# Squares merged on VectorE and the norm's factor by Ln and Exp, in a three-block transformer kernel

**Trace summary.** One profiled execution on the slowest core, in us unless ns is written; L12 is line 12 of the kernel. 1 busy time (PEld: TensorE's weight loads), 2 busy tenths in 40 slices (PEclk: granted clock), 3 DMA queues, 4 the chain that ended last, 5 costly groups with the idle time before them and its releaser, 6 DMA issues.

```text
span 1517.1 us, 20980 instructions
## 1 busy us (share of the span) xinstructions
PE 1443.8 (95%) x8510; PEld 1049.2 (69%) x8510; DVE 781.3 (51%) x1398; ACT 518.7 (34%) x1038; POOL 80.4 (5%) x78
## 2 busy tenths in 40 slices
PE   5999999999999999999999999999999999989987
PEld 3566878878788699878899997898344444343433
DVE  1336875777775797665556676596221212111113
ACT  2324222222444445554544566763111111101102
POOL 0201000000020143000100000010000000000000
PEclk9999999999999999999999999999999999999999
DMA  8783655555453433103556556439999999999995
GB/s 345 287 358 135 235 194 208 225 204 209 167 194 125 167 112 112 56 29 112 222 197 241 189 181 250 168 111 412 384 426 426 426 426 426 427 426 426 426 427 205
DMA packets 55285, 390.48 MB, mean 257 GB/s; under 512 B 6144, under 2 KB 6416, under 8 KB 9232
## 3 DMA queue, kind: packets, MB, share of 16 engines
q1 hardware_dynamic: 54608, 387.72, 64.5%
q10 hardware_dynamic: 576, 1.36, 0.2%
HBM read 388.01 MB, written 1.05 MB: 256 GB/s over the span
## 4 chain that ended last, share of the span: by engine, by line
PE 76%; DMA 15%; DVE 4%; ACT 3%; issue 2%; SPq 0%; DVEq 0%; ACTq 0%
PE twin L843 48%; DMA ring<-in_wblk 14%; PE twin L1435 12%; PE twin L774 2%; PE twin L754 2%; PE twin L1302 2%; PE twin L1420 1%; PE twin L1498 1%; PE twin L1120 1%; PE twin L1056 1%; PE twin L854 1%; DVE rst L2231 1%; PE twin L1080 1%; DVE wlo L2162 1%; DMA xnat<-in_xnat 1%
## 5 line engine op out<-in xcount | busy, mean ns | idle before, releaser
L2162 DVE TENSOR_TENSOR wlo<-ring,whi 128x512 fp32r<-128x512 f32 (+1 forms) x396 | 260.1, 706 | 129.0 <-ACT whi L1609 126.2
L1609 ACT ACTIVATE whi<-ring 128x512 fp32r<-128x512 f32 (+1 forms) x408 | 225.1, 612 | 179.2 <-PE twin L843 130.4
L843 PE MATMUL twin<-Hh,whi 128*128 128x256 f32 (+1 forms) x848 | 279.7, 330 | 3.6 <-DVE Hl L2240 2.1
L843 PE MATMUL twin<-Hl,whi 128*128 128x256 f32 (+1 forms) x848 | 277.5, 327 | 0.0
L843 PE MATMUL twin<-Hh,wlo 128*128 128x256 f32 (+1 forms) x848 | 277.4, 327 | 0.0
L1435 PE MATMUL twin<-ring,xg 128*64 128x512 f32 x896 | 229.3, 596 | 12.4 <-DMA ring<-in_wblk 10.1
L843 PEld LDWEIGHTS twin<-Hh,whi 128*128 128x128 f32 x848 | 161.5, 190 | 22.2 <-issue 7.2
L843 PE MATMUL twin<-hsp,whi 128*128 128x512 f32 (+1 forms) x704 | 173.0, 338 | 0.9 <-DVE hsp L2325 0.9
L843 PEld LDWEIGHTS twin<-Hh,wlo 128*128 128x128 f32 x848 | 161.4, 190 | 14.0
L843 PEld LDWEIGHTS twin<-Hl,whi 128*128 128x128 f32 x848 | 161.4, 190 | 13.7 <-issue 0.2
L1435 PEld LDWEIGHTS twin<-ring,xg 128*64 128x64 f32 x896 | 72.3, 137 | 123.5 <-issue 119.7
(11 more groups left out here) (368 smaller groups left out, 2063.7 us busy)
## 6 DMA issues: line engine op xcount, KB each, us to landing
ring<-in_wblk SPq DMA_DIRECT2D x337, 1024.0 KB, 9.4
small<-in_wblk SPq DMA_DIRECT2D x11, 1024.0 KB, 25.7
tmp<-in_wblk SPq DMA_DIRECT2D x10, 1024.0 KB, 26.2
ring<-in_wblk SPq DMA_DIRECT2D x10, 512.0 KB, 19.9
xnat<-in_xnat SPq DMA_DIRECT2D x4, 512.0 KB, 6.9
xT<-in_xin SPq DMA_DIRECT2D x1, 2048.0 KB, 11.7
tmp<-in_wblk SPq DMA_DIRECT2D x2, 512.0 KB, 19.8
small<-in_small SPq DMA_DIRECT2D x1, 738.0 KB, 7.6
```

Source lines behind the costliest of these rows:

```text
L843: t = e.matmul(out, a, b, start=start and n == 0, stop=stop and n == 2)
L1609: e.activation(hi, w, ACT.Copy).then_inc(*s_hi.up(m, h))
L2162: e.tensor_tensor(lo, w, hi.bitcast(F32), ALU.subtract).then_inc(*s_lov.up(m, h))
```

**Old kernel.**

- median of 3 runs: 1519.93 us (1518.14 to 1521.9)
- the profiled execution: 1519.03 us, span 1517.1 us
- PE, PEld busy: 1443.8 us (95%), 1049.2 us (69%)
- DVE, ACT, POOL busy: 781.3 us (51%), 518.7 us (34%), 80.4 us (5%)
- granted TensorE clock: 0.993 of full
- chain that ended last: PE 76%, DMA 15%, DVE 4%, ACT 3%, issue 2%
- four chunks of a norm's sum on TensorE (8 records): 3.70 us at 512 columns, 1.99 us at 256

**Task.**

```python
def rms_norm(x, gain):
    y = x * rsqrt(mean(x * x, axis=-1, keepdims=True) + 1e-6)
    return y * gain
def modulate(h, shift, scale):
    return h * (1.0 + scale) + shift
def swiglu(h, w_in, w_out):
    gate, up = split(h @ w_in, 2)
    return (silu(gate) * up) @ w_out
for i in range(2):
    sh1, sc1, g1, sh2, sc2, g2 = split(silu(c) @ w_ada[i] + b_ada[i], 6)
    x = x + g1 * mixer(modulate(rms_norm(x, gain[i, 0]), sh1, sc1))
    x = x + g2 * swiglu(modulate(rms_norm(x, gain[i, 1]), sh2, sc2), w_in[i], w_out[i])
    # the context tokens likewise, in the first block only
...
# third block: recurrence and linear attention, then 32 experts, top 2, and a final norm
```

**Modification.** Norms 1 to 4 no longer sum eight chunks on TensorE: VectorE adds most of the squares into chunk 0, and TensorE takes that, one to three single chunks, and chunk 7. No sum is taken in the middle of a stage any more. The factor is exp(-0.5 ln(mean + eps)), two activations, with their table set loaded ahead; the reciprocal goes. GpSimd writes no low parts. Of modulation blocks, six more are weighed on VectorE instead of multiplied on TensorE, and fewer `warm` products are made. In the feed-forwards the first tile's two products of the high part stand ahead of those of the low part, and the orders of the first products differ. The last output block of layer 1 goes by output chunk. The gains are formed earlier.

```diff
@@ -23,6 +23,7 @@
...
+LN_EXP = "natural_log_exp_and_others"
...
@@ -78,26 +79,15 @@
...
-POOL_ALL = [BLK["fin", 0, 1], BLK["din", DIN[1]], BLK["fin", 1, 1]]
-
-
-def pool_quarters(m):
-    return (0, 1, 2, 3) if m in POOL_ALL else ()
-
-
-def dve_quarters(m):
-    return () if m in POOL_ALL else (0, 1, 2, 3)
-
...
-WEIGHED = {(0, 3 + i): (("fin", 0, 4 * i + 4), 4 * i + 3) for i in range(5)}
+WEIGHED = {(0, 2 + i): (("fin", 0, 3 * i + 3), 3 * i + 2) for i in range(6)}
+WEIGHED.update({(1, 1 + i): (("fin", 0, 2 * i + 19), 2 * i + 18) for i in range(2)})
 WEIGHED.update({(1, 3 + i): (("fout", 0, j // 6, j % 6), (j, kk)) for i, (j, kk) in enumerate(((3, 1), (4, 1), (6, 1), (7, 1), (8, 1)))})
-WEIGHED.update({(2, 4 + i): (("fin", 1, 4 * i + 8), 4 * i + 8) for i in range(4)})
-PE_ROWS = {n: range(8) if n < 3 else range(3) if n < 8 else range(4) for n in (0, 1, 2, 6, 7, 8)}
+WEIGHED.update({(2, 1 + i): (("fin", 1, 2 * i + 4), 2 * i + 4) for i in range(7)})
+PE_ROWS = {n: range(8) if n < 3 else range(2) if n == 6 else range(1) for n in (0, 1, 2, 6, 7, 8)}
...
-    for _after, _s, _ks in ((("din", DIN[1]), 0, range(3)), (("fin", 1, 1), 1, range(3)), (("win", WIN[0]), 2, range(4))):
+    for _after, _s, _ks in ((("din", DIN[1]), 0, range(2)), (("fin", 1, 1), 1, range(1)), (("win", WIN[0]), 2, range(1))):
...
-FIRST_PAIRS = [(0, 0), (0, 1), (0, 2), (1, 0), (0, 3), (0, 4), (1, 1), (0, 5), (0, 6), (1, 2), (0, 7)] + [(1, k) for k in range(3, KC)]
-FIRST_UNITS = [x for k in range(KC) for x in [(0, k)] + [(1, k // 2), (2, k // 2)] * (k % 2 and k < 7)] + [(u, k) for k in range(3, KC) for u in (1, 2)]
+FIRST_PAIRS = [(0, 0), (1, 0), (0, 1), (1, 1), (0, 2), (0, 3), (1, 2), (0, 4), (0, 5), (0, 6), (0, 7)] + [(1, k) for k in range(3, KC)]
+FIRST_UNITS = [(u, k) for k in range(4) for u in range(3)] + [(0, 4), (0, 5), (1, 4), (2, 4), (0, 6), (1, 5), (0, 7), (2, 5)] + [(u, k) for k in (6, 7) for u in (1, 2)]
...
@@ -332,6 +322,8 @@
         NORM_A[6, 0] = col("gfin", 0, 8)
         NORM_DST = (None, FH[0], AH, FH[1], XH, hM, hM)
         SUM_BANK = (None, 5, 3, 5, 3, 5, 4)
+        ACT_SQUARES = (None, (0, 2, 4, 6), (0, 2, 4, 5, 6), (0, 2, 4, 6), (0, 2, 4, 5, 6))
+        MERGED = (None, range(7), range(4), range(6), range(6))
 
 
 
...
@@ -798,13 +787,20 @@
...
-            def sums(r, cs=range(KC)):
-                pe_sums(e, r, cs)
+            def sums(r):
+                n = NORM_N[r]
+                e.wait_ge(*s_sqm.at(r))
+                e.matmul(bank[SUM_BANK[r]][:, 0:n], ones, NORM_SQ[r][:, 0, 0:n], start=True, stop=False)
+                for c in range(MERGED[r][-1] + 1, KC - 1):
+                    e.wait_ge(*s_sqa.at(r, c))
+                    e.matmul(bank[SUM_BANK[r]][:, 0:n], ones, NORM_SQ[r][:, c, 0:n], start=False, stop=False)
+                e.wait_ge(*s_sql.at(r))
+                e.matmul(bank[SUM_BANK[r]][:, 0:n], ones, NORM_SQ[r][:, KC - 1, 0:n], start=False, stop=True).then_inc(*s_sum.up(r))
 
...
@@ -906,20 +898,27 @@
                     ada_rows(*MODS[c])
                 if c == 1:
                     ada_cols(1)
-                if c == 6:
-                    sums(1, range(4))
             ada_cols(2)
-            sums(1, range(4, KC))
-            warm(6, 7)
+            sums(1)
+            warm(3, 7)
+
+            def first_products(layer, ws, x):
+                n, r, last = FN[layer], 2 * layer + 1, len(NORM_STREAMS[2 * layer + 1]) - 1
+                e.wait_ge(*s_nh.at(r, 0, last))
+                for m in range(2):
+                    for i in range(2):
+                        e.matmul(bank[m][:, 0:n], ws[i][:, 0, m * P:(m + 1) * P], x[0][:, 0, 0:n], start=i == 0, stop=False)
+                e.wait_ge(*s_nl.at(r, 0, last))
+                for m in range(2):
+                    e.matmul(bank[m][:, 0:n], ws[0][:, 0, m * P:(m + 1) * P], x[1][:, 0, 0:n], start=False, stop=False)
 
             def ffn(layer, around, after_chunk, after_block):
                 n = FN[layer]
                 H, hsp = FH[layer], FHSP[layer]
                 last = len(NORM_STREAMS[2 * layer + 1]) - 1
-                around(0)
                 if layer:
-                    sums(3, range(4, KC))
-                around(1)
+                    sums(3)
+                around()
 
                 first = [parts(("fin", layer, 0), KC), None]
                 for what, k in FIRST_PAIRS:
@@ -927,6 +926,9 @@
                         first[what] = parts(("fin", layer, what), KC)
                     if k % 2 == 0:
                         low_quarter(("fin", layer, what), k // 2)
+                    if (what, k) == (0, 0):
+                        first_products(layer, first[0], H)
+                        continue
                     if what == 0:
                         e.wait_ge(*s_nl.at(2 * layer + 1, k, last))
                     for m in range(2):
...
@@ -1122,11 +1132,9 @@
                     if k == KC - 1:
                         t.then_inc(*s_wmm.up(*tag, pr))
 
+            sums(2)
             ada_rows(6, range(2))
-            sums(2, range(4, KC))
-            ada_rows(6, range(2, 3))
             last_sum(6)
-            warm(4, 6)
             first_units()
             for u in range(3, 12):
                 unit(u)
@@ -1168,25 +1176,17 @@
...
-                if c == 6:
-                    sums(3, range(4))
                 attention_out(c, range(KC))
...
-            def around(x):
-                ada_rows(7, range(2, 3) if x else range(2))
-                if x:
-                    last_sum(7)
-                    warm(2, 6)
+            def around():
+                ada_rows(7, range(1))
+                last_sum(7)
 
             def after_chunk(p, m):
                 if m and p == 9:
                     ada_cols(7)
 
-            def after_block(j):
-                if j == 10:
-                    sums(4, range(4))
-
-            ffn(1, around, after_chunk, after_block)
+            ffn(1, around, after_chunk, lambda j: None)
...
@@ -1306,11 +1306,9 @@
                 if ks[-1] == KC - 1:
                     t.then_inc(*s_wmm.up("wout", b))
 
-            ada_rows(8, range(2))
-            sums(4, range(4, KC))
-            ada_rows(8, range(2, 4))
+            sums(4)
+            ada_rows(8, range(1))
             last_sum(8)
-            warm(1, 2)
...
@@ -1626,7 +1624,9 @@
             def root(r):
                 n = NORM_N[r]
                 e.wait_ge(*s_sum.at(r))
-                e.activation(rst[:, 0, 0:n], bank[SUM_BANK[r]][:, 0:n], ACT.Sqrt, bias=eps, scale=1.0 / D).then_inc(*s_root.up(r))
+                e.activation(rst[:, 0, 0:n], bank[SUM_BANK[r]][:, 0:n], ACT.Ln, bias=eps, scale=1.0 / D).then_inc(*own_a.up())
+                e.wait_ge(*own_a.now())
+                e.activation(rst[:, 0, 0:n], rst[:, 0, 0:n], ACT.Exp, scale=-0.5).then_inc(*s_root.up(r))
...
@@ -1713,7 +1714,8 @@
 
                 if layer:
                     squares(3, ready, (6,))
-                split(4 * (BLK["fin", layer, 1] + 1))
+                e.preload_act_table_set(LN_EXP)
+                split(4 * BLK["fin", layer, 1] + (2 if layer else 4))
                 root(2 * layer + 1)
                 high(2 * layer + 1)
                 after_norm()
@@ -1758,8 +1760,9 @@
 
 
             split(4 * (BLK["din", DIN[0]] + 1))
-            e.wait_ge(*s_wmm.at("fend", 0, 1, 3))
-            squares(2, lambda c: e.wait_ge(*s_fx.at(0, c, 1)), (4, 6))
+            e.wait_ge(*s_hpl.at(0, 1, 7))
+            e.preload_act_table_set(LN_EXP)
+            squares(2, lambda c: e.wait_ge(*s_fx.at(0, c, 1)), (4, 5, 6))
             split(4 * (BLK["din", DIN[1]] + 1))
             root(2)
             high(2)
...
@@ -2065,22 +2069,9 @@
...
-            def split(upto):
-                while at[0] < min(upto, len(SPLIT)):
-                    m = at[0]
-                    at[0] += 1
-                    for h in pool_quarters(m):
-                        w, hi, lo = quarter(m, h)
-                        e.wait_ge(*s_hi.at(m, h))
-                        e.tensor_tensor(lo, w, hi.bitcast(F32), ALU.subtract).then_inc(*s_log.up(m, h))
-
...
@@ -2199,15 +2176,26 @@
...
                 n = NORM_N[r]
                 ready(c)
-                e.tensor_tensor(NORM_SQ[r][:, c, 0:n], xT[:, c, 0:n], xT[:, c, 0:n], ALU.mult).then_inc(*s_sqv.up(r, c))
+                t = e.tensor_tensor(NORM_SQ[r][:, c, 0:n], xT[:, c, 0:n], xT[:, c, 0:n], ALU.mult)
+                t.then_inc(*(s_sqv.up(r, c) if c < KC - 1 else s_sql.up(r)))
+
+            def merge(r, cs):
+                n, sq = NORM_N[r], NORM_SQ[r]
+                for c in cs:
+                    e.wait_ge(*(s_sqa if c in ACT_SQUARES[r] else s_sqv).at(r, c))
+                    if c == 1:
+                        e.wait_ge(*s_sqa.at(r, 0))
+                    else:
+                        e.wait_ge(*own_v.now())
```

(119 more changed lines are left out.)

47 lines of the change are left out of this document (11 added, 36 removed).

**Outcome.** The kernel now needs 1.5% less time.

| | before | after |
|---|---|---|
| median, five runs each | 1519.93 us (1518.14 to 1521.9) | 1497.36 us (1495.05 to 1499.16) |
| ratio | | 0.9848, 95% interval 0.9833 to 0.9863 |
| profiled execution, its span | 1519.03 us, 1517.1 us | 1499.16 us, 1497.4 us |
| PE, DVE, ACT, POOL busy | 1443.8, 781.3, 518.7, 80.4 us | 1418.9, 797.9, 519.8, 68.1 us |
| PE waiting for a low part of a weight, in all | 2.5 us | 2.0 us |

The kernel became 22.6 us faster; 25 us was forecast. The execution that was profiled after is the slowest of its five, so the two traces lie only 19.7 us apart.

What follows compares the result with a forecast made beforehand. TensorE was taken to bound the kernel up to the experts, with each norm's chain deciding when products begin. Gains of 11.4, 8.8, 5 and 1.5 us, 26.7 in all, less 2 us gave about 25 us: 1495 us, range 1488 to 1505.

Steps and rivals of the forecast that it cites:

- TensorE is the bound and the expert stage shifts whole: Up to the experts TensorE is busy 95% of the span; an earlier start should shift the expert stage, near 426 GB/s, whole.
- A second activation in place of the reciprocal, 8.8 us at five norms: Between root and first scaling: saves 2.6 us at norms 1 and 2, about 1.2 us at norms 3, 4 and last.
- The early sums, 11.4 us: Sums inside full TensorE work go: 3.7 us each for norms 1 and 2, 1.99 us each for norms 3 and 4.
- The shorter late sums, 5 us: Later sums shrink from four chunks to one, or to three or four, ending 1 to 1.5 us earlier at four norms.
- High parts first, 1.5 us at norms 1 and 3: Where the first product stood 1.3 to 1.6 us behind for the low part: about 0.7 us saved at two norms.
- The extra work of VectorE, a loss of 2 us: Added quarters, merges and weighings cost about 1 us at norm 1 and 1 us in feed-forward waits for low parts.
- the danger of 33 us: First feed-forward: TensorE waits for low parts at 44 blocks, 0.75 us each, giving 1528 us; slower by over 0.3%: 2%.
- The six weighings, priced only as a burden: Six weighings counted among VectorE's added work, most of it lying where VectorE is half idle; no gain of their own claimed.

**Why the prediction was right in total, and where its parts were not.**

**The measured time is 22.6 us lower, mainly for two reasons of about equal size: the sums in mid-stage are gone, and the gaps that the norms leave between the stages became shorter.** The four early sums were 11.2 us by the length of their records before. The gap from the last product of a stage to the first of the next went from 11.8 to 7.5 us at norm 1, from 12.2 to 7.9 at norm 2, from 8.1 to 5.6 at norm 3 and from 7.9 to 8.2 at norm 4, 10.7 us in all. Of these, 7.9 us are the factor made by two activations instead of a root and a reciprocal (from the root to the first scaled chunk 4.1 us became 1.5 at norms 1 and 2, and 2.3 became 1.0 at norms 3 and 4), 0.7 us the sums that end earlier, and 2.2 us the shorter way from the first scaled chunk to the first product. Read at one record that both kernels make, the changed kernel gained about 8.1, 7.8, 3.9 and 1.8 us at norms 1 to 4 and 4.2 us in the third block behind them. It gave back 4.8 us behind norm 2, and 0.9 us ahead of norm 1, where its trace has half clock at 75.4 us and the one before has none.

Two causes were priced by themselves. With root and reciprocal put back the kernel took 1513.9 us, and 1510.2 us when the old filler (products of constants ahead of the first products) was put back as well, against 1497.4 us: 12.9 to 16.6 us. With products of the length of the early sums put back it took 1503.2 us: 5.8 us. These prices, and that of the modulation blocks below, add up to more than the gain, so they overlap and cannot be added.

*TensorE is the bound and the expert stage shifts whole.* Right: the changed kernel stood 20.2 us ahead of before at the first expert and 20.1 us at the last, with the transfers at 425 to 427 GB/s in nearly every slice of that stage on both sides.

*A second activation in place of the reciprocal, 8.8 us at five norms.* Right in mechanism, and in size at four of them: with the filler in place the reciprocal cost 2.7, 2.7, 1.6 and 1.2 us at norms 1 to 4, 8.2 us. At the last norm the first scaled chunk stands 1.3 us nearer to its root, but little of that reaches the end: from that root to the end of the kernel it is 9.1 to 9.2 us in the three traces with the reciprocal and 8.8 to 9.4 us in the five without. The last store of the output lands 0.9 to 1.6 us later behind the first scaled chunk in these five; why, no run shows. Two things were missed. Without the old filler the reciprocal's length becomes idle time of TensorE, 3.3 us at norm 1, and half clock follows there: 5.3 us lost instead of 2.7. And the root's table set mattered beyond the norm: the third block's Exp and Ln share the new set, five table loads of 1.28 us go from ScalarE, and a wait of TensorE for ScalarE there fell from 2.88 us in all three kernels with the reciprocal to 1.60 us in all five without. That is 1.3 us in every trace, and another 1.7 us where half clock had followed the longer wait, as it did before. The sum of the prediction has no term for this.

*The early sums, 11.4 us.* Three of the four terms hold where the products were put back (3.2, 3.5 and 1.7 us). The fourth, 2.0 us at norm 4, was not seen there: TensorE waits 2.6 us for the merged squares, and extra work ahead of it costs nothing. It is the shortfall of the late sum at norm 4 (next step), seen from the other side. The timed difference, 5.8 us, is smaller than the three because the trace with the products back lacks two stretches of half clock behind norm 2 that the changed kernel's has, 2.4 us.

*The shorter late sums, 5 us.* This step failed, in size and in its reason. From the end of the stage's products to the root it is 5.0 us before and 4.4 after at norm 1, 5.5 and 4.3 at norm 2, 3.8 and 3.3 at norm 3, but 3.8 and 5.4 us at norm 4: 0.7 us in all. At norm 2 the late sum did not shrink, it grew from four matmuls to five (3.7 to 4.4 us); it ends earlier because two modulation blocks, 1.9 us, that stood ahead of it now stand behind it. And fewer matmuls do not bring the sum forward at norm 4, where the merges on VectorE stand behind four low parts of a weight and three residual additions and end 2.5 us behind the stage's last product; half clock then stretched the three matmuls by another 1.0 us.

*High parts first, 1.5 us at norms 1 and 3.* From first scaled chunk to first product 2.6 us became 1.6 at norm 1, and 2.0 became 1.2 at norm 3: 1.7 us, right by the traces; no run undid it alone.

*The extra work of VectorE, a loss of 2 us, and the danger of 33 us.* Of the 2 us, 0.8 us came, and the danger did not: TensorE's waits for low parts of weights went from 2.5 to 2.0 us, and the 0.8 us were lost in the first feed-forward, of which 0.65 us were not lost where the six weighings were taken off VectorE. (The merges are 19, where the prediction counted 21.) Instead 4.8 us were lost where nothing had been foreseen: the new order of the attention's first products finishes the first of them later, the transposes waited 3.1 us for GpSimd's rotation, and half clock followed, 1.7 us. With the old order the wait went, 2.0 us of other waits came, and 2.2 us of the loss came back in the trace. The same 3.1 us wait had no half clock behind it in the kernel with products of the early sums' length put back, so 1.7 us of this loss depend on the execution.

*The six weighings, priced only as a burden.* This is the largest hole. With the six modulation blocks back on TensorE, behind the sums, the kernel took 1507.1 us, 9.7 us more. Their own 0.53 us apiece is the small part. They hold slots of the ring at norms 2 and 3, where with GpSimd's low parts gone the next load waits for a low quarter that VectorE writes behind the norm, and the next weights land too late: 3.5 us lost at norm 2, 3.8 us at norm 3. So of two halves of one change, one took away an early release and the other made it needless. This is read from the traces; the two halves were not undone apart.

That the total came near is in part luck. The late sums fell short by 4.3 us and 4.8 us went behind norm 2, while the third block gave 4.2 us that had no term, and of the 2 us of losses on VectorE 0.8 us came. Of the 4.2 us, 1.3 us are the half clock ahead of the first expert, which came behind the same wait of TensorE in five of the eight traces, before among them, and not in that of the changed kernel. What stays open: how much of the 9.7 us would remain with GpSimd writing its low parts again, which was not run, and whether the 2.2 us of the order and the 1.3 us of a filled wait at norm 4, both seen in one trace each, can be had in the median.

**What to carry to other kernels.**

Price a change at a gap by the chain that ends it, and then ask what else used the gap: here filler that held the clock, loads that had time to land, an order of products tuned to the old pace, and a table set that the activations of the next stage use too. Replacing eight matmuls by additions on another engine pays by the matmuls' length in mid-stage, but at the stage's end only as far as that engine's own queue lets the additions finish in time. When two parts of a change touch the same ring of buffers, undo them together as well as alone before giving either a price.

**What the runs showed of the hardware.**

- A reciprocal on VectorE of 512 columns took 3.35 us where a multiplication of the same size took 0.69 us; of 256 columns 1.75 against 0.42 us. Exp and Ln on ScalarE took 0.63 and 0.69 us for 512. The Trainium skill, "VectorE: DVE Perf Modes", section "First, the fixed hardware budget", says that the reciprocal is an iterative divide with a repeat count of 8; the factor of 4.9 here fits with a repeated operation, and no run looked inside.
- The granted clock fell to half (1.2 GHz) behind idle times of TensorE of 2.6 us (norm 4 of the changed kernel), 3.1 us (transposes) and 3.3 us (norm 1 with the reciprocal), for 3.4, 3.4 and 6.8 us. With the time filled it stayed at full at norm 4 and at norm 1. It is not certain each time: with the reciprocal back, 3.7 us idle at norm 2 had none behind it, nor had the same 2.6 us at norm 4 with reciprocal and filler back, nor the same 3.1 us at the transposes with the products of the early sums' length back. Executions also differ in half-clock stretches inside the attention (669 and 686 us in the changed kernel, none there with the wait at norm 4 filled), about 2 us of difference without a change of code. The Trainium skill, "TensorE: Matmul & The Clock Gate", section "HAM oscillation — how this bites in real kernels", tells of the same pattern, waits followed by a throttled stretch.
- Exchanging the table set cost ScalarE 1.28 us, and the next activation began 0.02 us behind it. Where TensorE waited for ScalarE in the third block, one load less on the way made the wait 1.28 us shorter.
